# A two-block transformer kernel: TensorE enters phases on data semaphores, and the banks of the convolution's pairs are exchanged

### What does this kernel compute?

```python
# block 1: four branches on h = rms(x); each is a set of heads on projections of h
y_fox = forgetting_attention(...); y_lru = rg_lru(conv4(h @ Wx), h @ Wg)
y_sb = stick_breaking_attention(...); y_mem = attention on mem
mixed = sum_n sigmoid(h @ Wgate[n]) * (y[n] @ Wbranch[n]);  x = x + mixed @ w_out
...
# block 2, a layer: attention, gated linear attention (gla), convolution
o_gla = rmsnorm(gla(q, k, v, gates)) * silu(r)
glu = a * sigmoid(g);  y = depthwise_conv31(glu) + b
y_conv = silu(layernorm(y) * g + be) @ w_conv_o
out = (g_att * (o_att @ w_att_o) + g_gla * (o_gla @ w_gla_o) + g_conv * y_conv) @ w_out
```

### What was edited?

Ten phases of the first block and both `conv` phases enter TensorE's list `ahead`. Their bodies get waits for the last readers of the banks that they write, in place of the barrier. In the convolution of layer 0 the banks of the two pairs are exchanged (5, 6, 7 and 2, 3, 4), one turn is peeled: the first `open_pair` runs ahead of the loop, with the mixing projection of pair 0 between its second and third product; the loop has seven turns and ends with the next turn's `open_pair` and `mix`. `conv_norm` runs four gates instead of three before the barrier in layer 0, two instead of one in layer 1, in other banks. In gla of layer 1 the variance goes to bank 6, and VectorE copies the keys before it makes the first distances.

```diff
@@ gla
+        gla_mean_bank = (bank[0], bank[6])
-                    m = pe.matmul(bank[0][:, 0:n], const("mean256"), dist[:, e, 0:n], start=e == 0, stop=e == 1)
+                    m = pe.matmul(gla_mean_bank[s.layer][:, 0:n], const("mean256"), dist[:, e, 0:n], start=e == 0,
+                                  stop=e == 1)
...
                         pe.wait_ge(*s.before("r_taken"))
+                        if s.layer:
+                            pe.wait_ge(*s.before("head_rstd"))
@@ stick
                 for k in range(2):
+                    if not s.attends:
+                        pe.wait_ge(*s.earlier(("conv_done", "gate_taken")[k], 0))
                     project_pair(s, k)
...
+                if not s.attends:
+                    pe.wait_ge(tally.sem("phase_done"), WORKERS * s.number)
                 project_pair(s, 2)
@@ merge1_rest
+                    if n == 3:
+                        pe.wait_ge(*s.earlier("taken_out0", 0))
@@ conv (layer 1)
+                pe.wait_ge(*s.earlier("gla_end", 0))
                 for b in range(2):
@@ conv_strassen (conv of layer 0)
-                def open_pair(j):
-                    acc, top, cross = (bank[2 + 3 * j + i][:, 0:S] for i in range(3))
+                def open_pair(s, j, begins=False):
+                    acc, top, cross = (bank[5 - 3 * j + i][:, 0:S] for i in range(3))
...
+                    if begins:
+                        pe.wait_ge(*s.earlier("state1", 0))
                     product(acc, a[:, EVEN, :], H[:, EVEN, CTX], first=True).then_inc(*s.tick(f"p1{j}"))
                     pe.wait_ge(*s.before(f"first_taken{j}"))
+                    if begins:
+                        pe.wait_ge(*s.earlier("r_taken", 1))
                     product(top, a[:, ODD, :], H[:, ODD, CTX], first=True).then_inc(*s.tick(f"p2{j}"))
+                    if begins:
+                        pe.wait_ge(*s.earlier("head_rstd", 0))
+                        pe.wait_ge(*s.before(f"mixed{j}"))
+                        project(s, 3 * j + 1, bank[j][:, :], slice(0, T2), src=Y2[j], tick=False)
+                        pe.wait_ge(*s.earlier("r_taken", 0))
                     pe.wait_ge(tally.sem("t_summed"), 2)
...
-                for j in range(2):
-                    open_pair(j)
-                    pe.wait_ge(*s.before(f"mixed{j}"))
-                    project(s, 3 * j + 1, bank[j][:, :], slice(0, T2), src=Y2[j])
-                    close_pair(j)
+                def rest(s):
+                    close_pair(s, 0)
+                    open_pair(s, 1)
+                    mix(s, 1)
+                    close_pair(s, 1)
+
+                def middle(s, following):
+                    rest(s)
+                    open_pair(following, 0)
+                    mix(following, 0)
+
+                return lambda s: open_pair(s, 0, begins=True), middle, rest
@@ conv_norm_first
-                one, two = (1, 3) if s.layer else (3, 5)
+                def gate(c):
+                    project(s, c, bank[2 + (c + 3 + s.layer) % 6][:, 0:n], cols)
+
+                one, two = (2, 3) if s.layer else (4, 5)
@@ TensorE's list
-                ahead=[("fox_first", 0), ("out1", 0), ...
+                ahead=[("conv", 0), ("conv", 1), ("fox_first", 0), ("fox", 0), ("fox_last", 0), ("lru_in", 0), ("stick_first", 0), ("stick", 0),
+                       ("stick_last", 0), ("memory_first", 0), ("memory", 0), ("memory_last", 0), ("merge1", 0), ("out1", 0), ...
@@ VectorE, gla
-                distances(0)
+                if s.layer == 0:
+                    distances(0)
                 dve.wait_ge(*s.done("unit", 1))
                 dve.tensor_copy(gk, bank[1][:, :]).then_inc(*s.tick("k_taken"))
+                if s.layer:
+                    distances(0)
```

More of the change, by code:

```diff
@@ L1309, in conv, with conv_strassen @@
                     project(s, 3 + 2 * b, bank[3 + 2 * b][:, 0:n], cols, src=Y2[b])
-            def conv_strassen(s):
+            def conv_strassen():
                 def product(out, w, b, first=False):
@@ L1335, in open_pair, with mix, close_pair @@
                     pe.wait_ge(*s.done(f"v2_held{j}"))
-                    product(acc, sums[2], conv_t[2]).then_inc(*s.tick(f"v3{j}"))
-                def close_pair(j):
-                    acc, cross = bank[2 + 3 * j][:, 0:S], bank[4 + 3 * j][:, 0:S]
+                    for c in range(KC // 2):
+                        m = pe.matmul(acc, sums[2][:, c, :], conv_t[2][:, c, :], start=False, stop=c == KC // 2 - 1,
+                                      skip_group_check=True)
+                        if begins and c == 0:
+                            m.then_inc(*s.tick("unit"))
+                    m.then_inc(*s.tick(f"v3{j}"))
+                def mix(s, j):
+                    pe.wait_ge(*s.before(f"mixed{j}"))
+                    project(s, 3 * j + 1, bank[j][:, :], slice(0, T2), src=Y2[j])
+                def close_pair(s, j):
+                    acc, cross = bank[5 - 3 * j][:, 0:S], bank[7 - 3 * j][:, 0:S]
                     pe.wait_ge(tally.sem("t_summed"), 4)
@@ L1356, in conv_norm_first @@
                 n, cols = T2 - c0, slice(c0, T2)
-                for name in (("gate0", "mixed0", "gate1", "mixed1") if s.layer else ("acc_taken0", "first_taken0", "cross_taken0")):
-                    pe.wait_ge(*s.earlier(name, 0))
-                one, two = (1, 3) if s.layer else (3, 5)
+                def gate(c):
+                    project(s, c, bank[2 + (c + 3 + s.layer) % 6][:, 0:n], cols)
+                one, two = (2, 3) if s.layer else (4, 5)
                 for c in range(one):
-                    project(s, c, bank[2 + c][:, 0:n], cols)
+                    if s.layer == 0:
+                        pe.wait_ge(*s.earlier(("acc_taken0", "first_taken0", "cross_taken0", "acc_taken1")[c], 0))
+                    gate(c)
                 pe.wait_ge(tally.sem("phase_done"), WORKERS * s.number)
@@ L1369, in conv_norm_first @@
                         pe.wait_ge(*s.done("gate_conv", c - 6))
-                    project(s, c, bank[2 + c % 6][:, 0:n], cols)
+                    gate(c)
             run(pe, {"prepare": prepare, "fox": fox, "lru_in": lru_in,
@@ L1378, in _ @@
                      "post_mixer": layernorm, "ln_ffn": layernorm, "up2": up2, "down2": down, "post_ffn": layernorm, ("down2", 0): down_strassen,
-                     ("conv", 0): conv_strassen, "conv_norm": conv_norm_first, "mix_out": mix_out},
-                ahead=[("fox_first", 0), ("out1", 0), ("down1", 0), ("conv_norm", 0), ("merge2", 0), ("mix_out", 0),
+                     ("conv", 0): conv_strassen(), "conv_norm": conv_norm_first, "mix_out": mix_out},
+                ahead=[("conv", 0), ("conv", 1), ("fox_first", 0), ("fox", 0), ("fox_last", 0), ("lru_in", 0), ("stick_first", 0), ("stick", 0),
+                       ("stick_last", 0), ("memory_first", 0), ("memory", 0), ("memory_last", 0), ("merge1", 0), ("out1", 0), ("down1", 0), ("conv_norm", 0), ("merge2", 0), ("mix_out", 0),
                        ("conv_norm", 1), ("merge2", 1), ("out2", 1), ("down2", 1), ("up1", 0), ("attend_first", 0), ("attend_first", 1), ("attend", 0),
@@ L1686, in layernorm @@
                         act.wait_ge(*s.done("unit", c))
-                        act.activation(sg_conv[:, c, 0:n], bank[2 + c % 6][:, 0:n], ACT.Sigmoid)\
+                        act.activation(sg_conv[:, c, 0:n], bank[2 + (c + 3 + s.layer) % 6][:, 0:n], ACT.Sigmoid)\
                            .then_inc(*s.tick("gate_conv"))
@@ L1802, in gla @@
                 act.wait_ge(*s.done("variance"))
-                rsqrt(s, eq[:, 0:n], bank[0][:, 0:n], ek[:, 0:n], 1.0, "head_rstd")
+                rsqrt(s, eq[:, 0:n], gla_mean_bank[s.layer][:, 0:n], ek[:, 0:n], 1.0, "head_rstd")
             def conv(s):
@@ L1817, in hold @@
                 def hold(j, made, to):
-                    act.activation(to, bank[2 + 3 * j][:, 0:S], ACT.Copy).then_inc(*s.tick(f"{made}_held{j}"))
+                    act.activation(to, bank[5 - 3 * j][:, 0:S], ACT.Copy).then_inc(*s.tick(f"{made}_held{j}"))
                 def sigmoid(ap, name, src=None, scale=1.0):
@@ L1838, in conv_strassen @@
                         act.wait_ge(*s.before("mixed1"))
-                        sigmoid(gate_two[:, CTX], "acc_taken0", src=bank[2][:, 0:S], scale=-1.0)
+                        sigmoid(gate_two[:, CTX], "acc_taken0", src=bank[5][:, 0:S], scale=-1.0)
                     act.wait_ge(*s.done(f"cross_taken{j}"))
@@ L2685, in conv_glu_left @@
                 dve.wait_ge(*s.done("unit", 5))
-                dve.scalar_tensor_tensor(padded[:, 0, PAD:PAD + S], glu_c[:, CTX], -1.0, bank[5][:, 0:S],
+                dve.scalar_tensor_tensor(padded[:, 0, PAD:PAD + S], glu_c[:, CTX], -1.0, bank[2][:, 0:S],
                                          ALU.mult, ALU.mult).then_inc(*s.tick("acc_taken1"))
@@ L2690, in conv_glu_right @@
                 dve.wait_ge(*s.done("c121"))
```

(8 more changed lines are left out.)

### What does the profiler show before the change?

How to read it: one execution, slowest core, us unless ns; L and a number is a source line. 1 busy time by engine, 2 the same in 40 slices (tenths; PEclk the granted TensorE clock), 3 DMA queues, 4 the chain that set the end, 5 groups by cost and what they waited for, 6 DMA issues and landing times.

```text
span 3139.2 us, 41510 instructions
## 1 busy us (share of the span) xinstructions
PE 3043.5 (97%) x13922; PEld 2422.2 (77%) x13922; DVE 1628.4 (52%) x3317; ACT 671.6 (21%) x1609; POOL 66.8 (2%) x109
## 2 busy tenths in 40 slices
PE   9999999999999999999999999999999999999998
PEld 8888788888885566767775578888866778887887
DVE  4456326666663466758886254444343666753111
ACT  3334210000003333311112031110053431022001
POOL 0000001100110000000000000000000000000000
PEclk9999999999999999999999999999999999999999
DMA  5243357756761111112221202222211223433443
GB/s 187 92 145 104 134 189 267 267 201 212 256 240 54 43 42 53 57 55 86 81 80 60 94 27 94 91 83 87 87 54 45 75 69 115 153 110 122 151 162 105
DMA packets 105000, 363.25 MB, mean 116 GB/s; under 512 B 11488, under 2 KB 17632, under 8 KB 104800
## 3 DMA queue, kind: packets, MB, share of 16 engines
q1 hardware_dynamic: 90832, 310.92, 29.3%
q0 software_dynamic: 14096, 51.39, 4.5%
HBM read 361.21 MB, written 1.05 MB: 115 GB/s over the span
## 4 chain that ended last, share of the span: by engine, by line
PE 84%; DVE 7%; issue 5%; ACT 2%; DVEq 1%; DMA 0%; ACTq 0%; SPq 0%
PE bank L568 34%; PE bank L1315 6%; PE bank L931 6%; PE bank L999 4%; PE bank L1212 3%; PE bank L1106 3%; PE bank L579 3%; PE bank L835 2%; PE bank L943 2%; PE bank L1224 2%; PE bank L851 1%; PE bank L1269 1%; PE bank L596 1%; PE bank L798 1%; PE bank L1081 1%
## 5 line engine op out<-in xcount | busy, mean ns | idle before, releaser
L568 PE MATMUL bank<-H,W 128*128 128x256 f32 (+1 forms) x3488 | 821.8, 393 | 11.9 <-DVEq L305 5.2
L568 PEld LDWEIGHTS bank<-H,W 128*128 128x128 f32 x3488 | 664.1, 191 | 148.6 <-issue 58.4
L568 PE MATMUL bank<-YG,W 128*128 128x256 f32 (+1 forms) x1856 | 481.4, 416 | 2.7 <-issue 1.1
L568 PEld LDWEIGHTS bank<-YG,W 128*128 128x128 f32 x1856 | 352.1, 190 | 114.1 <-issue 73.9
L1106 PE MATMUL bank<-H,W 128*128 128x512 f32 (+1 forms) x320 | 119.0, 510 | 2.5 <-ACT H L1681 2.5
L1212 PE MATMUL bank<-W,H 128*128 128x256 f32 x512 | 118.4, 382 | 0.0
L1389 ACT ACT_TABLE_LOAD x21 | 26.9, 1283 | 371.4 <-DVEq L305 370.3
L1212 PEld LDWEIGHTS bank<-W,H 128*128 128x128 f32 x512 | 95.7, 192 | 13.5 <-issue 1.9
L931 PE MATMUL bank<-MX,SQ 128*128 128x256 f32 x480 | 105.2, 379 | 0.0
L931 PEld LDWEIGHTS bank<-MX,SQ 128*128 128x128 f32 x480 | 91.2, 190 | 12.4
L1106 PEld LDWEIGHTS bank<-H,W 128*128 128x128 f32 x320 | 59.3, 190 | 48.5 <-issue 39.9
(11 more groups left out here) (441 smaller groups left out, 4463.3 us busy)
## 6 DMA issues: line engine op xcount, KB each, us to landing
W<-stream SPq DMA_DIRECT2D x556, 512.0 KB, 3.3
WORK<-ada POOLq DMA_DIRECT2D x59, 512.0 KB, 3.9
SQ<-ada POOLq DMA_DIRECT2D x28, 512.0 KB, 5.3
W<-stream SPq DMA_DIRECT2D x24, 384.0 KB, 3.1
YG<-ada POOLq DMA_DIRECT2D x9, 512.0 KB, 4.6
W<-stream SPq DMA_DIRECT2D x16, 128.0 KB, 2.4
CN<-consts SPq DMA_DIRECT2D x1, 1984.0 KB, 15.4
X<-x_in SPq DMA_DIRECT2D x2, 512.0 KB, 5.2
```

The costliest lines, as they stand in the source:

```text
L568: m = pe.matmul(out_ap, W[u][:, c, :], src[:, c, cols], start=first and c == 0, stop=last and c == k - 1)
```

### How fast was the old version?

| | before |
|---|---|
| median of 3 runs | 3141.78 us (3141.51 to 3145.3) |
| the profiled execution's own time | 3141.05 us |
| span of its trace | 3139.2 us |
| TensorE busy (matmul) | 3043.5 us, 97% |
| VectorE / ScalarE / GpSimd busy | 52% / 21% / 2% |
| mean granted TensorE clock | 0.996 |
| TensorE's share of the chain that ended last | 84% |

### What did the forecast say?

TensorE, busy 97% of the span, was taken to bound the kernel. Gains of 8 + 6.5 + 2.5 + 4 + 4 = 25 us were to bring 3141.8 to 3117 us, range 3108 to 3128 us, with chance 0.91 of faster.

### What happened to the run time?

Faster: a run takes 1.0% less time than it did.

| | before | after |
|---|---|---|
| median of 4 runs | 3143.54 us (3141.51 to 3147.68) | 3113.57 us (3110.17 to 3115.91) |
| ratio after to before | | 0.990, 95% interval 0.9886 to 0.9915 |
| the profiled execution's own time | 3141.05 us | 3115.91 us |
| span of its trace | 3139.2 us | 3114.1 us |
| TensorE busy (matmul) | 3043.5 us | 3040.7 us |

What follows compares the result with a forecast made beforehand.

Steps and rivals of the forecast that it cites:

- First block: Ten first-block phases now start on their data; their barrier waits add up to 11.4 us, 8 us counted as gain.
- About half of the waits ahead of attention logits: First-block entries followed by attention heads: logits need keys and queries finished shortly ahead of the barrier, so about half counted.
- three entries taken in full: First block: lru_in waits 1.24 us, then 32 slow matmuls (8.65 against 7.07 us); stick_first waits 2.13 us; memory 1.28 us.
- Convolution of layer 0: Layer 0 convolution entry: two products and a 7 us mixing projection fill the time until VectorE's sums, 6.5 us gained.
- The two parts named: Layer 0 convolution entry: a 4.49 us wait, and first 16 matmuls taking 6.53 us, about 3 us over the usual rate.
- Norm stage of layer 0: Layer 0 norm stage: fourth 7 us gate covers a 2.08 us wait for last taps; 2.5 us with slow matmuls.
- Layer 1: Layer 1: convolution (3.00 us wait) and norm stage (2.94 us wait) enter without a stop, slow matmuls gone; 4 us each.
- two gates cover the barrier: Layer 1 norm stage: after an entry without a stop, two gates cover the barrier; part of the 4 us there.
- The danger named: Layer 0 convolution loop: each of seven turns might wait 4.5 us, 31 us eating the gain, 3148 us; 0.04 slower overall.

### Why was the prediction right, and where its steps were off?

The forecast was 25 us less, 3117 us; 30.0 us less were measured, 3113.57 us. The main cause is the one forecast: TensorE bounds the kernel, stood idle behind the barrier at the phase entries while it had independent work, and now does that work. One part of the gain, 4.4 us at the norm stage of layer 1, came from a list of bank waits instead. With the ten entries of the first block alone entered on data the kernel took 10.9 us less (ratio 0.9965), with the changes to the second block alone 20.1 us less (0.9939), and together they make up the 30 us.

- **First block, forecast 8 us.** The trace shows 8.9 us. About half of the waits ahead of attention logits was expected to stay, since VectorE and ScalarE finish the queries and keys shortly ahead of the barrier. That step failed: none of the ten entries waits for data now, and idle time fell from 11.4 to 3.8 us. What is left is issue time, time in which TensorE waits for nothing that the profile shows, for which the forecast had no term. It is about as long as the 3.4 us expected to stay, so part of the agreement is luck. Nor do the terms add up to 8: three entries taken in full are 6.2 us with the slow matmuls at lru_in, half of the other seven is 3.4 us, together 9.6 us.
- **Convolution of layer 0, forecast 6.5 us.** 6.35 us, and the reason given held: the 7.03 us mixing projection fills the time until VectorE's sums. With that projection put back behind the products TensorE waited 5.58 us for the sums, and the turn took 0.8 us longer than behind the barrier. The two parts named, a wait of 4.5 us and 3 us of slow matmuls, are 7.5 us, and the forecast does not say which 1 us it left out; the trace shows 7.1 us of the two, less 0.55 us in a new wait for ScalarE and small gaps. As a price of the half clock (TensorE granted 1.2 of 2.4 GHz) the 3 us are too much: with the old wait filled by extra matmuls the slow ones ran at full rate, and only 1.3 us came of it, since VectorE's sums then set the next start.
- **Norm stage of layer 0, forecast 2.5 us.** 4.0 us. The wait of 2.08 us was seen; the slow matmuls behind it, about 1.9 us, were under-counted. With three gates ahead of the barrier instead of four a wait of 2.15 us and the slow matmuls came back, 4.1 us in all.
- **Layer 1, forecast 4 us at the convolution and 4 us at the norm stage.** 4.0 and 4.4 us. The step "two gates cover the barrier" failed: one gate covers it as well, without any wait, and the stretch to the next phase is 34.34 us with either. The wait there was not the barrier: its row names VectorE's last addition, not the drain. Before, the first gate stood for 2.94 us behind a list of waits for the readers of four banks, that addition the last of them; its own bank had been read 9.9 us before the wait began. The new banks need no such list. That the list and not the bank held it up is read from the code and the trace; no run kept the bank and dropped the list.
- **Left out:** the earlier copy of the keys in gla of layer 1; gla's stretch is 1.4 us shorter in the trace, which no run takes alone.
- **The danger named,** that each of the seven turns of the peeled loop might wait 4.5 us, did not show: TensorE's lead over the kernel before is the same, within 0.02 us, at both ends of the loop.

The gains read stage by stage are 29 us. Half-clock time behind the waits is about 7.6 us of that (1.5 at lru_in, 1.3 and 1.9 in layer 0, 1.4 and 1.5 in layer 1), the waits themselves are the rest, about 21.5 us. The 1.3 us are those of the filled wait; in the changed kernel the same matmuls are 2.8 us shorter. The profiled execution lost 4.8 us in three stretches that were not touched, where the half clock fell behind waits that are as long as before. Why the clock falls behind such a wait in one execution and not in another was not settled, so part of what the half clock seems to give back at one entry is chance: at lru_in, behind the same 1.24 us of waiting, the matmuls ran at full rate with the second block's changes alone.

### What carries over to other kernels?

Where one engine bounds a kernel, list its idle time at every barrier and ask for each what the engine could do meanwhile that needs nothing from the engines still behind the barrier: entering early pays as much as there is such work, and here a 7 us projection moved ahead of three products made the difference between 6.35 us and nothing. A list of waits that covers more banks than the next matmul writes holds it up as a barrier does, here for 2.94 us: wait for each bank just ahead of the matmul that writes it, or write a bank that is free already. Count half-clock time behind a wait as part of its price, but only as far as no other engine sets the next start.

### What did the runs show of the hardware that was not expected?

- The half clock behind a wait is not fixed by the wait. Behind the same 2.76 us ahead of the same 16 matmuls they took 3.69 us in five of the seven kernels traced here and 5.38 us in two; behind lru_in's 1.24 us, 32 matmuls took 8.65 us in the kernel before and 7.17 us with the second block's changes alone. The Trainium skill, in "TensorE: Matmul & The Clock Gate", Part 1, calls the number of slow matmuls at the start of one and the same kernel run-variable. The rows here lie within a kernel, and vary likewise.
- Matmuls whose results nobody uses keep the clock up: with the wait ahead of the convolution filled the granted clock behind it was 1.00 instead of 0.50. The Trainium skill, in the same part of "TensorE: Matmul & The Clock Gate", says that the array is throttled by default and that activity releases it; this run agrees as far as it goes, since there activity kept the clock up.
